# Global attention's value product with the exponentials as stationary operand

## What was changed

For A, each block of 128 exponentials by 128 queries becomes the stationary operand, and v with a 65th column of ones moves. The result has queries on partitions and the row sum beside each head's 64 features. VectorE inverts 8 sums per partition and multiplies them onto the features (`dve_a_norm`), TensorE transposes the normalised f32 block back to features on partitions into bank 6 (`pe_a_tr`, new kind "atr" in the work list, at step 6 of the next group), and VectorE multiplies by the gate in place (`dve_a_post`). V gets 66 columns per slot. The loads of x for the residual: two tiles after the transposing DMAs of block 14, four after those of block 15; before, four after block 13 and two after block 14.

```diff
-        V = bf16v(o_V, 2048).rearrange("p (b d) -> p b d", b=16)
+
+        V66 = bf16v(o_V, 2112).rearrange("p (s d) -> p s d", s=64)
...
-        Os = f32v(o_A + 2048, 512)
-        Rs = f32v(o_A + 2560, 512)
+        On = f32v(o_A + 2048, 512)
+        ident_f = f32v(o_A + 2560, 128)
...
+                work[m0 + 6].append(("atr", G - 1, 0, 0))
                 work[m0 + 7].append(("bpv", G - 1, 0, 0))
...
-                if n == 13:
-                    e.wait_ge(s_f, number[("ga", 3, 1)] + 1)
-                    for tb in range(4):
+                if n == 14:
+                    e.wait_ge(s_f, number[("ga", 3, 0)] + 1)
+                    for tb in range(2):
                         sp_xr(e, tb)
-                if n == 14:
-                    e.wait_ge(s_f, number[("ga", 3, 2)] + 1)
-                    for tb in range(4, NXR):
-                        sp_xr(e, tb)
+            e.wait_ge(s_f, number[("ga", 3, 2)] + 1)
+            for tb in range(2, NXR):
+                sp_xr(e, tb)
...
                 pe_out(e, tb)
+                if tb == 1:
+                    pe_a_tr(e, 15)
                 if tb == 3:
                     pe_b_pv(e, NT - 1)
...
-            st, sp_ = (kb == 0), (kb == NT - 1)
             if i == 0:
                 e.wait_ge(s_rt, n_rt(12))
                 e.wait_ge(s_vev, 8)
-            if kb == 0 and g >= 1:
-                e.wait_ge(s_apc, 2 * g)
             e.wait_ge(s_exp, i + 1)
-            e.matmul(bank(OB1, lo), V[:, kb, 0:64], pt[:, 0, :], start=st, stop=sp_)
-            e.matmul(bank(OB1, hi), V[:, kb, 64:128], pt[:, 1, :], start=st, stop=sp_)
-            e.matmul(bank(OB2, lo), ones_bf, pt[:, 0, :], start=st, stop=sp_)
-            e.matmul(bank(OB2, hi), ones_bf, pt[:, 1, :], start=st, stop=sp_).then_inc(s_pv, 1)
+            for u in range(2):
+                if kb == 0 and g >= 1:
+                    e.wait_ge(s_apc, 2 * g - 1 + u)
+                for t in range(4):
+                    mm = e.matmul(bank(OB[u])[:, 66 * t:66 * t + 65], pt[:, u, 128 * t:128 * t + 128], V66[:, 4 * kb + u, 0:65],
+                                  start=(kb == 0 and t == 0), stop=(kb == NT - 1 and t == 3))
+            mm.then_inc(s_pv, 1)
+
+        def pe_a_tr(e, g):
+            pe_wait_bank6(e, ("atr", g, 0))
+            if g == 0:
+                e.wait_ge(s_init, 7)
+            e.wait_ge(s_apc, 2 * g + 2)
+            for t in range(4):
+                mm = e.transpose(bank(6)[:, 128 * t:128 * t + 128], On[:, 128 * t:128 * t + 128], ident_f)
+            mm.then_inc(s_atr, 1)
...
-                    mm = e.matmul(bank(6, parts), V[:, n - 1 + c, 128 + 64 * u:192 + 64 * u], pt[:, :, u, :, c, :], start=(c == c0), stop=(c == c1 - 1))
+                    mm = e.matmul(bank(6, parts), V66[:, 4 * (n - 1 + c) + 2 + u, 0:64], pt[:, :, u, :, c, :], start=(c == c0), stop=(c == c1 - 1))
...
-            e.activation(out=V[:, 2 * i:2 * i + 2, :], in_=bank(7).rearrange("p (b d) -> p b d", b=2), func=AF.Copy).then_inc(s_vev, 1)
+            e.activation(out=V66[:, 8 * i:8 * i + 8, 0:64], in_=bank(7).rearrange("p (s d) -> p s d", s=8), func=AF.Copy).then_inc(s_vev, 1)
...
-            e.memset(ones_bf, 1.0).then_inc(s_init, 1)
-            e.memset(ones_f, 1.0).then_inc(s_init, 1)
+            e.memset(V66.rearrange("p (b u) d -> p b u d", u=4)[:, :, 0:2, 64:65], 1.0).then_inc(s_init, 1)
...
+            e.memset(ones_f, 1.0).then_inc(s_init, 1)
+            e.wait_ge(d_cbf, 16)
+            e.tensor_copy(out=ident_f, in_=ident_bf).then_inc(s_init, 1)
...
-                    dve_a_copy(e, G)
+                    dve_a_norm(e, G)
                 for k, a, b, part in (work[m] if m < nM else ()):
                     if k == "bpv":
                         dve_b_out(e, a)
+                    elif k == "atr":
+                        dve_a_post(e, a)
                     elif k == "g1":
                         dve_gate_row(e, a)
                     elif k == "g2":
                         dve_gate_copy(e, a)
                     elif part == 1:
                         dve_feat(e, k, a, b)
-                if 1 <= G < 16 and k8 < 4:
-                    dve_a_recip(e, G - 1, k8)
-                if 1 <= G < 16 and k8 == 4:
-                    dve_a_post(e, G - 1)
                 for k, a, b, part in (work[m - 3] if 3 <= m < nM + 3 else ()):
                     if k in ("ga", "gb") and part == 1:
                         dve_gt(e, k, a, b)
...
                     dve_b_den(e, (m - 2) // 8, ((m - 2) % 8) // 4)
             for tb in range(NT):
                 dve_y(e, tb)
-                if tb < 4:
-                    dve_a_recip(e, 15, tb)
+                if tb == 1:
+                    dve_a_post(e, 15)
                 if tb == 3:
                     dve_b_out(e, NT - 1)
-                if tb == 4:
-                    dve_a_post(e, 15)
...
-        def dve_a_copy(e, g):
+        def dve_a_norm(e, g):
+            ops = psum[:, OB[0]:OB[1] + 1, 0:264].rearrange("p u (t d) -> p u t d", t=4)
+            o4 = On.rearrange("p (t u d) -> p t u d", t=4, u=2)
             e.wait_ge(s_pv, NT * (g + 1))
+            e.reciprocal(out=rc.rearrange("p (u t) -> p u t", u=2), in_=ops[:, :, :, 64]).then_inc(s_ar, 1)
+            e.wait_ge(s_ar, g + 1)
             if g >= 1:
-                e.wait_ge(s_ap, 6 * g)
-            e.tensor_copy(out=Rs, in_=bank(OB2)).then_inc(s_apc, 1)
-            e.tensor_copy(out=Os, in_=bank(OB1)).then_inc(s_apc, 1)
-
-        def dve_a_recip(e, g, k):
-            qsl = slice(128 * k, 128 * k + 128)
-            if k == 0:
-                e.wait_ge(s_apc, 2 * g + 2)
-            e.reciprocal(out=Rs[:, qsl], in_=Rs[:, qsl]).then_inc(s_ap, 1)
+                e.wait_ge(s_atr, g)
+            for u in range(2):
+                e.tensor_tensor(out=o4[:, :, u, :], in0=ops[:, u, :, 0:64], in1=rc[:, 4 * u:4 * u + 4].unsqueeze(2).broadcast_to([128, 4, 64]),
+                                op=ALU.mult).then_inc(s_apc, 1)
 
         def dve_a_post(e, g):
             hp, qc = g // 4, g % 4
             qsl = slice(qc * 512, (qc + 1) * 512)
-            e.wait_ge(s_ap, 6 * g + 4)
+            e.wait_ge(s_atr, g + 1)
             e.wait_ge(s_gt, gate_number[("ga", hp, qc)] + 1)
-            e.tensor_tensor(out=Rs, in0=Rs, in1=GT[:, hp, qsl], op=ALU.mult).then_inc(s_ap, 1)
-            e.wait_ge(s_ap, 6 * g + 5)
-            e.tensor_tensor(out=GT[:, hp, qsl], in0=Os, in1=Rs, op=ALU.mult).then_inc(s_ap, 1)
+            e.tensor_tensor(out=GT[:, hp, qsl], in0=bank(6), in1=GT[:, hp, qsl], op=ALU.mult).then_inc(s_ap, 1)
```

More of the change, by code:

```diff
@@ L114, in build_program @@
         o_X = region(1024)
-        o_V = region(2048)
+        o_V = region(2112)
         o_BT = region(3072)
@@ L118, in build_program @@
         o_B = region(7680)
-        o_SM = region(1168)
+        o_SM = region(1024)
         assert off[0] <= TOTAL_WORDS
@@ L156, in build_program @@
         ident_bf, sel_q, sel_k = cbf[:, 0:128], cbf[:, 128:256], cbf[:, 256:384]
-        ones_bf = bf16v(small(32), 32)
         c_sb = f32v(small(8), 8)
@@ L176, in build_program @@
         es = f32v(small(128), 128)
-        ones_f = f32v(small(128), 128)
-        assert sm[0] <= o_SM + 1168
+        ones_f = ropec[:, 0:128]
+        rc = f32v(small(8), 8)
+        assert sm[0] <= o_SM + 1024
         wab = [bf16v(o_G + i * 2048, 2048).rearrange("p (k n) -> p k n", k=8) for i in range(4)]
@@ L249, in build_program @@
         s_v, s_vev, s_pf, s_pfe = sem("s_v"), sem("s_vev"), sem("s_pf"), sem("s_pfe")
-        s_qk, s_exp, s_pv, s_apc, s_ap = sem("s_qk"), sem("s_exp"), sem("s_pv"), sem("s_apc"), sem("s_ap")
+        s_qk, s_exp, s_pv, s_ar, s_apc, s_atr, s_ap = sem("s_qk"), sem("s_exp"), sem("s_pv"), sem("s_ar"), sem("s_apc"), sem("s_atr"), sem("s_ap")
         s_f, s_fev, s_tanh, s_gt = sem("s_f"), sem("s_fev"), sem("s_tanh"), sem("s_gt")
@@ L274, in a_banks @@
             return (0, 1) if i % 2 == 0 else (2, 3)
-        OB1, OB2 = 4, 5
+        OB = (4, 5)
         def out_bank(tb):
@@ L317, in build_program @@
         gate_number = {job: k for k, job in enumerate(gates)}
-        in_bank6 = [w[0:3] for ws in work for w in ws if w[3] == 0] + [("bpv", NT - 1, 0)]
+        in_bank6 = [w[0:3] for ws in work for w in ws if w[3] == 0] + [("atr", 15, 0), ("bpv", NT - 1, 0)]
         order6 = {job: k for k, job in enumerate(in_bank6)}
@@ L543, in pe_program @@
                         pe_b_pv(e, a)
+                    elif k == "atr":
+                        pe_a_tr(e, a)
                     elif k == "g1":
@@ L668, in pe_wait_bank6 @@
                 e.wait_ge(s_bo, a + 1)
+            elif kind == "atr":
+                e.wait_ge(s_ap, a + 1)
             elif kind == "g1":
@@ L733, in pe_out @@
             if tb % 4 == 0:
-                e.wait_ge(s_ap, 6 * (13 + tb // 4))
+                e.wait_ge(s_ap, 13 + tb // 4)
             e.wait_ge(s_bo, tb + 1)
@@ L751, in act_program @@
```

(2 more changed lines are left out.)

## What the kernel has to compute

```python
def one_block(qblk):                       # branch A, per block of queries
    s = jnp.einsum('bqkgd,bskd->bkgqs', qblk, k, preferred_element_type=jnp.float32) * scale
    p = jax.nn.softmax(s, axis=-1)
    return jnp.einsum('bkgqs,bskd->bqkgd', p.astype(v.dtype), v)
...
oa = global_attention(qa, ka, va) * jax.nn.silu(ga)
ob = window_attention(qb, kb, vb, rel_table, sink_b[l]) * jax.nn.silu(gb)
y = jnp.concatenate([oa, ob], axis=-1) @ w_out[l]
x = x + gate[:, None, :] * rms_norm(y, g_post[l])
```

## Where the time went without the edit

| | |
|---|---|
| time, median of 3 runs | 573.49 us (573.38 to 575.0) |
| the profiled execution: its time | 574.08 us |
| its span on the slowest core (core 1) | 572.5 us |
| spans of the 8 cores | 564.9 to 572.5 us |
| granted TensorE clock, mean over the span, by core | 0.965 to 0.982 |
| TensorE matmul busy | 479.7 us (84%) |
| ScalarE busy | 416.9 us (73%) |
| VectorE busy | 378.9 us (66%) |
| GpSimd busy | 165.2 us (29%) |
| chain that ended last | TensorE 44%, DMA 17%, ScalarE 12%, issue 12% |

### One profiled run, no edit

How to read it: one execution, slowest core, us unless ns; L and a number is a source line. 1 busy time by engine, 2 the same in 40 slices (tenths; PEclk the granted TensorE clock), 3 DMA queues, 4 the chain that set the end, 5 groups by cost and what they waited for, 6 DMA issues and landing times.

```text
span 572.5 us, 10598 instructions; the slowest of 8 cores (564.9 to 572.5 us)
## 1 busy us (share of the span) xinstructions
PE 479.7 (84%) x3014; PEld 192.7 (34%) x3014; DVE 378.9 (66%) x718; ACT 416.9 (73%) x736; POOL 165.2 (29%) x118
## 2 busy tenths in 40 slices
PE   0145599789899999898999898999988988799994
PEld 0042165344233333333333333333333322334441
DVE  0446367873047777878777887786888737649876
ACT  1302555244599999999999999999999869964443
POOL 1520997455003123112312211311321223420000
PEclk9999689899899999999999999999999979999998
DMA  7999887435501211211331212131117484998983
GB/s 116 204 150 232 193 200 182 135 108 84 97 0 29 57 29 29 57 28 29 66 38 27 54 32 29 29 54 31 29 29 129 59 108 56 237 170 236 281 300 147
DMA packets 77867, 58.69 MB, mean 103 GB/s; under 512 B 55138, under 2 KB 69234, under 8 KB 77044
## 3 DMA queue, kind: packets, MB, share of 16 engines
q1 hardware_dynamic: 67060, 36.42, 26.8%
q0 software_dynamic: 10752, 21.60, 21.3%
HBM read 48.12 MB, written 10.50 MB: 102 GB/s over the span
## 4 chain that ended last, share of the span: by engine, by line
PE 44%; DMA 17%; ACT 12%; issue 12%; DVE 7%; POOL 6%; SPq 1%; ACTq 0%; DVEq 0%; POOLq 0%
PE psum L690 10%; PE psum L744 10%; ACT big L848 8%; PE psum L642 7%; PE psum L656 6%; PE psum L658 5%; DMA big<-x 4%; DMA scr<-row 4%; DMA big<-big 4%; DMA big<-w_ada 4%; ACT big L862 3%; PE psum L624 2%; PE psum L718 2%; DVE big L1080 2%; POOL big L466 1%
## 5 line engine op out<-in xcount | busy, mean ns | idle before, releaser
L848 ACT ACTIVATE big<-psum 128x1024 bf16<-128x1024 f32 x256 | 248.2, 1027 | 16.8 <-PE psum L643 14.2
L490 POOL TENSOR_TENSOR big<-big 128x1536 bf16<-128x1536 f32 (+1 forms) x32 | 84.7, 2648 | 241.3 <-DVE big L1094 241.3
L1080 DVE CUSTOM_DVE_ANT_0 big<-psum,big 128x384 f32<-128x384 f32 (+1 forms) x128 | 75.2, 587 | 50.7 <-PE psum L718 49.2
L656 PE MATMUL psum<-big 128*64 128x512 bf16 x256 | 100.4, 392 | 5.0 <-DVE big L1026 2.6
L642 PE MATMUL psum<-big 64*128 64x512 bf16 x256 | 84.9, 383 | 21.4 <-ACT big L848 20.5
L657 PE MATMUL psum<-big 128*64 128x512 bf16 x256 | 100.8, 394 | 0.0
L659 PE MATMUL psum<-big 128*64 128x512 bf16 x256 | 97.8, 382 | 0.0
L658 PE MATMUL psum<-big 128*64 128x512 bf16 x256 | 97.8, 382 | 0.0
L690 PE MATMUL psum<-big 128*128 128x512 bf16 x352 | 92.1, 384 | 0.0
L643 PE MATMUL psum<-big 64*128 64x512 bf16 x256 | 86.0, 387 | 0.0
L862 ACT ACTIVATE big<-big 128x384 f32<-128x384 f32 (+1 forms) x128 | 78.3, 612 | 6.4 <-DVE big L1080 5.9
(11 more groups left out here) (117 smaller groups left out, 674.3 us busy)
## 6 DMA issues: line engine op xcount, KB each, us to landing
big<-x SPq DMA_DIRECT2D x24, 512.0 KB, 7.1
out<-big SPq DMA_DIRECT2D x15, 512.0 KB, 3.2
big<-w_ada POOLq DMA_DIRECT2D x6, 1024.0 KB, 11.5
big<-x POOLq DMA_DIRECT2D x8, 512.0 KB, 9.5
big<-w_col POOLq DMA_DIRECT2D x13, 256.0 KB, 9.4
big<-big SPq DMA_DIRECT2D x80, 32.0 KB, 3.6
scr<-row POOLq DMA_DIRECT2D x1, 2048.0 KB, 24.9
big<-w_out POOLq DMA_DIRECT2D x8, 256.0 KB, 7.0
```

The lines of the kernel that those rows point to most:

```text
L490: e.tensor_tensor(out=P4[hb][:, :, jsl], in0=s4[hb][:, :, jsl], in1=den[:, i0:i0 + 4].unsqueeze(2).broadcast_to([128, 4, 128 * (c1 - c0)]) ...
L656: e.matmul(bank(OB1, lo), V[:, kb, 0:64], pt[:, 0, :], start=st, stop=sp_)
L848: e.activation(out=PT[i % 4], in_=psum[:, sL:sL + 2, :], func=AF.Exp, scale=0.125).then_inc(s_exp, 1)
L1080: e.tensor_tensor_reduce(out=s4[hb][:, h % 4, jsl], in0=bank(7)[:, 0:128 * (c1 - c0)], in1=BT[:, h, jsl], scale=-0.125, scalar=nsink[:, h: ...
```

## On the chip

New time over old: 0.962, so faster.

| | before | after |
|---|---|---|
| time, median of 4 runs | 573.43 us | 551.61 us (550.81 to 552.4) |
| ratio, after to before | | 0.962 (95%: 0.9587 to 0.9654) |
| profiled execution, slowest core's span | 572.5 us | 549.3 us |

The kernel became 21.8 us faster.

The account below looks back on a forecast made before the run. The prediction took ScalarE as the limit between 200 and 450 us, with TensorE bounding the output stage. It took 7 us of ScalarE's idle time off and 0 for the output stage: 573.5 - 7 = 566.5 us, range 556 to 577.

Parts of the forecast that it names:

- The gain can't pass the idle time: Attention stage: ScalarE's own work stays as long, so the gain is capped by its idle time, 11.3 us in 250, about 16.
- the share: Attention stage: a little under half of ScalarE's idle time of about 16 us was expected to go, 7 us.
- TensorE's new product: Value product on TensorE: eight 65-column matmuls per 128 keys at 35 to 54 ns, 0.28 to 0.43 us instead of 0.43.
- The feared case: Value product: loads don't hide, small matmuls take some 80 ns, TensorE outlasts ScalarE, about 588 us; chance of slower 0.20.
- The f32 transposes: TensorE, attention stage: they give back perhaps 1 us per group of sixteen key blocks, in a step without projections.
- VectorE sheds near 5 us per group: Normalisation on VectorE: four 945 ns reciprocals become one tiny one, products get cheaper, near 5 us of 22 per group.
- The first value product of a group waits less: Start of each group on TensorE: VectorE's shorter work shortens this wait; no separate size given.
- Moving the x loads is worth 0: Transposing DMAs and output stage: moving the loads frees little, later loads land in time, output stage gains 0.

## Looking back

### Why the prediction was wrong

It forecast 566.5 us, with a range from 556 to 577; the time was 551.6 us. The direction was right, the gain three times too small.

**The main cause.** TensorE's shorter value product, and behind it VectorE's shorter normalisation, let ScalarE run its instructions back to back. In the attention stage ScalarE's idle time, counted from the starts of its instructions, fell from 29.0 to 7.8 us, and the stage became 21.2 us shorter, the same amount. A step is two iterations, each for one head pair, 512 queries and 128 keys; sixteen iterations make a group, and the stage has the groups 0 to 15. Per step the product of exponentials with v went from 0.89 us (four slots of concurrent 512-column matmuls) to 0.50 us (sixteen matmuls of 65 columns at 31 ns). The next scores come that much earlier, and ScalarE's step fell to its own need: 2.65 to 2.40 us in a plain step. With only the row-sum matmuls taken from the kernel before (all but one key block in sixteen), the twelve middle groups, 1 to 12, went from 263.7 to 251.0 us; the change took them to 247.2. With two matmuls per iteration, whose results nobody reads, put into the kernel after, they went back up to 254.1 us, and the added time stood before the exponentials that wait for the scores (0.8 to 7.1 us).

In the last three groups, a fifth of the gain, it was the other way round (one trace each, mean of the cores). They took 65.6 us before and 61.5 after; fewer row-sum matmuls alone left them at 65.7, less VectorE work alone brought 63.5, both together 61.9.

**"The gain can't pass the idle time": wrong, and the step that failed.** I added up the idle time that the groups of instructions list for ScalarE, 11.3 us in 250 or about 16 in the stage, called that the ceiling, and took a little under half, 7 us. That ScalarE's own work would not get shorter was right. But on ScalarE the end of one record overlaps the start of the next: in the kernel before a long exponential's record lasts 1.03 us, and the next instruction can start 0.90 us after it. An engine whose records just touch is therefore waiting some 0.13 us at each, and nothing lists that as idle. Counted by start-to-start spacing, ScalarE was idle 17.8 us in the 263.7 us of the middle groups and 29.0 in the whole stage of 353. The second half of the error was the share, for which no working was given: not a little under half went but nearly three quarters, 29.0 to 7.8 us (17.8 to 1.2 in the middle groups), since both of its sources, late scores from TensorE and late window scores from VectorE, were shortened at once. The two halves weigh about the same: the right ceiling with the forecast's share gives a gain of 13 us, the right share with the forecast's ceiling 12. The Trainium skill says this of the records (Perfetto Trace Analysis, Optimizing Scalar/DVE Operations): part of a profiled instruction's latency "overlaps with the next instruction"; the spacing of 0.90 us under records of 1.03 agrees.

**TensorE's new product, estimated at 35 to 54 ns per small matmul: somewhat too dear.** It measured 31 ns, so TensorE saved 0.39 us per step where the estimate allowed 0 to 0.30. The full stationary loads hide behind each other and behind the columns: the loads follow each other at 29 ns, though the record of one lasts 98. The feared case, loads that don't hide and 80 ns each, didn't come. The Trainium skill (TensorE: Matmul & The Clock Gate, LDWEIGHTS) has a formula by columns that makes one load of 128 columns some 107 ns, an estimate; that is near the record of one load, 98 ns, and far from the spacing of 29 ns that a row of them costs. The Trainium skill (TensorE: Matmul & The Clock Gate, Weight-path perf modes) tells of a fast weight load for blocks of 128 columns that aren't FP32, measured at about twice as fast; half of 107 ns, an estimate, is still more than that spacing, and no run here shows which of the two held. The f32 transposes, guessed at 1 us per group, took 0.63 us from the first start to the last end of their four matmuls.

**VectorE sheds near 5 us per group: right in size, small in worth in the middle groups.** It shed 6.5 - 1.7 = 4.8 us. With that work left out of the kernel before (no reciprocals, one product fewer) and TensorE as it was, the middle groups fell only from 263.7 to 261.1 us: the window exponentials then came in time, and ScalarE waited for TensorE instead. With both shortened in the kernel before, they reached 248.8 us, so TensorE's and VectorE's shorter work together are 14.9 of the 16.5 us there. In the groups 13 to 15 VectorE's share was the larger, as said above.

**The first value product of a group waits less: right, and read from the traces only.** In the kernel before, TensorE could start a new group's sums only after two copies of 0.69 us, and VectorE came late to them. The timeline of the kernel before at the start of the ninth group:

```profile
323.48 2.75 POOL L490 TENSOR_TENSOR big<-big 128x1536 bf16<-128x1536 f32 x1 [7.12 <-DVE big L1094]
...
323.78 2.99 DVE L1057 SCALAR_TENSOR_TENSOR big<-big 128x512 bf16<-128x512 f32 x1
...
327.59 0.69 DVE L1025 COPY big<-psum 128x512 f32<-128x512 f32 x1
...
328.20 0.68 DVE L1026 COPY big<-psum 128x512 f32<-128x512 f32 x1
...
329.13 0.38 PE L656 MATMUL psum<-big 128*64 128x512 bf16 x1 [0.96 <-ACT big L848]
...
331.63 1.02 ACT L848 ACTIVATE big<-psum 128x1024 bf16<-128x1024 f32 x1 [0.82 <-PE psum L643]
```

A gate product (L1057) that runs beside GpSimd's normalisation takes 2.99 us, the copies slip behind it, the value product starts 0.96 us late, and 2.5 us later ScalarE stands 0.82 us. (The row names ScalarE's L848 as what ended the wait; the exponential that this product needs had ended at 326.56 us, and the second copy, which it also needs, at 328.88.) In five of the twelve middle groups (4, 5, 8, 9 and 12) the second step lasted 3.55 us on average, and 2.44 us after the change. In the change's form a bank is free after one tiny reciprocal and one product of 0.42 us. With TensorE's value products long in both (0.89 and 0.92 us per step) and VectorE light in both, the step took 3.55 us in the old form and 2.81 in the new, so 5 x 0.74 = 3.7 of the 7.0 us between those two kernels lie here. No run changed this wait alone; its exact share stays open, and it is small once TensorE is short (2.86 us for that step in the old form with both reductions).

**Moving the x loads is worth 0: right against the old pace as far as the trace tells, wrong at the new one.** After the last exponential the kernel took 66.8 us before and 67.1 after, so nothing was gained there, and in the kernel before no core waited over 1.0 us for the last transposing DMAs. But the kernel after with the loads put back where they were was about 3 us slower (ratios 0.9678 and 0.962 to the kernel before, with intervals that just overlap): with x issued ahead of them the transposing DMAs of the last block but one landed later, TensorE waited 2.5 to 3.8 us for them on four cores right before the output projection, and on these cores the end took 71 to 73 us. The kernel before with both engines' work shortened, which has the early loads too, shows the same on three cores. The move protects the gain.

### What to carry to other kernels

Take an engine's slack from the start-to-start spacing of its instructions against the shortest spacing that the trace shows for the same instruction, not from its busy share: here ScalarE was busy 47.6 of 50 us (200 to 250 us of the trace before) and yet had 17.8 of 263.7 us to give. When several engines feed the one that bounds, shortening one of them moves the wait to another, so cost them together. And when a stage gets shorter, look again at the transfers that used to hide in it.

### What the runs showed of the hardware that was not expected

- ScalarE's records grow along an unbroken run of instructions: on core 0 of the kernel after the long exponentials' records went from 1.31 us at 326 us to 1.39 at 340, while their shortest spacing stayed 0.90 us, and after a gap of 0.05 us the next lasted 1.34; in the kernel before, with its many gaps, they are 1.00 to 1.08 us in the middle groups of core 1. So the busy time of the long exponentials rose in the page (248.2 to 272.5 us) as the kernel got faster.
- A full 128x128 bf16 stationary block for only 65 moving columns costs hardly more than the columns: 31 ns per pair of load and matmul at a granted clock of 1.00, 27 of which are 65 columns at 2.4 GHz.
- VectorE's product of 512 f32 columns (L1057) took 2.99 us beside GpSimd's tensor_tensor of 2.75 us, which had started 0.30 us earlier, and 0.63 us at 330.79 us in the same trace when none ran. In this core's attention stage (150 to 480 us) six of the products lasted 2.99 to 3.00 us, all beside such a GpSimd instruction, and none of the 22 that met none lasted over 0.69.
